# Sums of squares beside the stage before, and two weight tiles side by side, in a four-stage transformer forward pass

## The edit

- **`Sums`**: the squares of a norm are taken beside the stage that writes the residual. ACT squares feature group m as soon as DVE has written it (`Sums.act`), POOL adds groups 1 to 6 on to group 0 (`Sums.pool`, 48 adds in all), and PE has two products with ones instead of eight for each of X and C: one of POOL's sum, one of group 7's square. All six norms behind the first use it; in n2 only for X, C is summed as before (`pe_rest`).
- **`rstd_act`**: both logarithms ahead of both exponentials, with one table load between them; the load for the logarithms stands ahead of group 7's squares.
- **`products`**: an MLP's first two weight tiles run together: for each feature group the matmuls of tiles 0 and 1, X and C, go into two or four banks. Later tiles run as before. Tiles 0 and 1 are split during the stage before (at m = 4 and 5), for which their buffers lie at the end of the memory.
- In n2, gq's products stand ahead of C's sum. The splits of groups 0 and 1 stand in MLP 1's last half, at tile 62.
- PE no longer waits at six of its fences.

```diff
+    K.top = K.size - 4096
...
+class Sums:
+    def __init__(self, K, name, items, tmp, done):
+        self.K, self.name, self.items, self.tmp, self.done = K, name, items, tmp, done
+        self.acc = [K.row, K.sc.rearrange("p k j c -> p (k j c)")]
+    def at(self, m, j):
+        buf = self.tmp[(m * len(self.items) + j) % len(self.tmp)] if m else self.acc[j]
+        return buf[:, 0:self.items[j][1]]
+    def act(self, m):
+        K, s, name = self.K, self.K.act, self.name
+        if m == 7:
+            s.fine_ln()
+        for j, (x, n) in enumerate(self.items):
+            before = divmod(m * len(self.items) + j - len(self.tmp), len(self.items))
+            s.wait_ge(self.done(m, j), K.at(name, "added", *before) if before[0] > 0 else {})
+            s.e.activation(self.at(m, j), x[:, m, :], ACT.Square).then_inc(*s.up((name, "sq", m, j)))
+    def pool(self):
+        K, pool, name = self.K, self.K.pool, self.name
+        for m in range(1, 7):
+            for j, (x, n) in enumerate(self.items):
+                acc = self.acc[j][:, 0:n]
+                pool.wait_ge(K.at(name, "sq", m, j), K.at(name, "added", m - 1, j) if m > 1 else {})
+                pool.e.tensor_tensor(acc, acc, self.at(m, j), ADD).then_inc(*pool.up((name, "added", m, j)))
+    def pe(self):
+        K, pe, name = self.K, self.K.pe, self.name
+        for j, (x, n) in enumerate(self.items):
+            ps = K.bank(name, "ss", j)[:, 0:n]
+            pe.wait_ge(K.at(name, "added", 6, j))
+            pe.e.matmul(ps, K.ones, self.acc[j][:, 0:n], start=True, stop=False)
+            pe.wait_ge(K.at(name, "sq", 7, j))
+            pe.e.matmul(ps, K.ones, self.at(7, j), start=False, stop=True).then_inc(*pe.up((name, "ss", j)))
+def rstd_act(K, name, r, js):
+    s = K.act
+    s.fine_ln()
+    for j in js:
+        s.wait_ge(K.at(name, "ss", j))
+        s.e.activation(r[j], K.ps.of(name, "ss", j)[:, 0:r[j].shape[-1]], ACT.Ln, scale=1.0 / 1024,
+                       bias=K.eps[:, 0:1]).then_inc(*s.up(free(name, "ss", j)))
+    s.wait_ge(s.now())
+    s.ln_exp()
+    for j in js:
+        s.e.activation(r[j], r[j], ACT.Exp, scale=-0.5).then_inc(*s.up((name, "r", j)))
...
+    def roots(self, K):
+        s = K.act
+        s.wait_ge(*self.ready())
+        if self.sums:
+            rstd_act(K, self.key, self.r, range(self.summed))
+        for j in range(self.summed, len(self.items)):
+            self.squares(K, s, 0, j)
+            rstd_act(K, self.key, self.r, [j])
...
 def out0_act(K):
-    s, w = K.act, out0(K)
+    s, w, mlp = K.act, out0(K), Mlp(K, 0)
     w.act(1)
     s.wait_ge(K.at("cat", 0))
     cat_act(K, 4, 8)
-    for g in range(2, 4):
-        w.act(g)
+    for m in range(8):
+        if m in (0, 2):
+            w.act(2 + m // 2)
+        if m in (4, 5):
+            mlp.split_act(m - 4)
+        mlp.sums.act(m)
...
+        if m in (4, 5):
+            mlp.split_dve(m - 4)
...
+        self.sums.pe()
+        self.products((0, 1), [(t, pi) for t in range(2) for pi in range(len(self.items))])
+        for t in range(2, 64):
+            for pi in range(len(self.items)):
+                self.products((t,), [(t, pi)])
+    def products(self, tiles, outs):
+        K, pe, b = self.K, self.K.pe, self.b
+        half = tiles[0] // 8
+        hi, lo = (b.h, b.hid)[half % 2]
+        pe.wait_ge(*[K.at(*self.key("split", t)) for t in tiles])
+        banks = [K.bank(*self.key("out", t, pi)) for t, pi in outs]
+        for k in range(8):
+            pe.wait_ge(K.at(*self.key("h", k)) if half % 2 == 0 else K.at(*self.key("hid", half // 2, k)))
+            for (t, pi), ps in zip(outs, banks):
+                (x0, x1), (wh, wl) = b.parts[pi], b.W[t % 2]
+                ps = ps[:, 0:x1 - x0]
+                pe.e.matmul(ps, wh[:, k, :], hi[:, k, x0:x1], start=k == 0, stop=False)
+                pe.e.matmul(ps, wh[:, k, :], lo[:, k, x0:x1], start=False, stop=False)
+                mm = pe.e.matmul(ps, wl[:, k, :], hi[:, k, x0:x1], start=False, stop=k == 7)
+                if k == 7:
+                    mm.then_inc(*pe.up(self.key("out", t, pi), self.key("used", t)))
...
-    def act(self):
+    def act(self, sums, beside=None):
         K, s, b = self.K, self.K.act, self.b
-        for t in range(2):
-            self.split_act(t)
         self.norm_act()
         for t in range(64):
             half, m = divmod(t, 8)
             if t + 2 < 64:
                 self.split_act(t + 2)
             if half % 2:
+                if half == 7:
+                    if beside and m == 6:
+                        beside.act(0)
+                        beside.act(1)
+                    sums.act(m)
...
+            if beside and t == 62:
+                beside.dve(0)
+                beside.dve(1)
...
+    norm2(K).sums.pe()
     through(w.columns(0, "gq", 0, x, LAT, lambda k: K.at("n2", "h", k, 0), wide=True))
+    norm2(K).pe_rest(K)
...
-    w.act(22)
-    w.act(23)
+    for m in range(8):
+        if m in (0, 2):
+            w.act(22 + m // 2)
+        sums3(K).act(m)
...
+    for m in range(8):
+        last_sums(K).act(m)
...
-    pe.fence("out0")
+    pe.fence("out0", wait=False)
     Mlp(K, 0).pe()
-    pe.fence("mlp0")
+    pe.fence("mlp0", wait=False)
...
+    Mlp(K, 0).sums.pool()
     pool.fence("out0")
+    sums1(K).pool()
     pool.fence("mlp0")
```

More of the change, by code:

```diff
@@ L870, in dve @@
         v.wait_ge(*self.ready())
-        for j in range(len(self.items)):
+        for j in range(self.summed, len(self.items)):
             self.squares(K, v, 1, j)
@@ L892, in act @@
         s, key = K.act, self.key
-        s.wait_ge(*self.ready())
         for j, (h, x, n, s1, sh) in enumerate(self.items):
-            self.squares(K, s, 0, j)
-            ps, r = K.ps.of(key, "ss", j), self.r[j][:, 0:n]
-            s.wait_ge(K.at(key, "mm", 8 * j + 7))
-            s.fine_ln()
-            s.e.activation(r, ps[:, 0:n], ACT.Ln, scale=1.0 / 1024, bias=K.eps[:, 0:1]).then_inc(
-                *s.up(free(key, "ss", j)))
-            s.wait_ge(s.now())
-            s.ln_exp()
-            s.e.activation(r, r, ACT.Exp, scale=-0.5).then_inc(*s.up((key, "r", j)))
+            s.wait_ge(self.ready(j))
+            if j >= self.summed:
+                self.squares(K, s, 0, j)
+            rstd_act(K, key, self.r, [j])
             for k in range(8):
@@ L910, in dve @@
         v, key = K.dve, self.key
-        v.wait_ge(*self.ready())
         for j, (h, x, n, s1, sh) in enumerate(self.items):
-            self.squares(K, v, 1, j)
+            v.wait_ge(self.ready(j))
+            if j >= self.summed:
+                self.squares(K, v, 1, j)
             for k in range(9):
@@ L1820, in __init__ @@
         self.items = items[:len(self.b.parts)]
-        self.groups = [(m, pi) for m in range(8) for pi in range(len(self.items))]
+        tmp = self.b.sq if l == 0 else [K.a1.mixf[:, j * 512:j * 512 + 512] for j in range(3)]
+        self.sums = Sums(K, ("mlp", l), [i[0:2] for i in self.items], tmp, lambda m, j: K.at("mixed", l, m, j))
     def key(self, *a):
@@ L1957, in act, with dve @@
                     *s.up(self.key("hi", g), self.key("hid", half // 2, m)))
-    def dve(self):
+    def dve(self, beside=None):
         K, v, b = self.K, self.K.dve, self.b
-        for t in range(2):
-            self.split_dve(t)
         self.norm_dve()
@@ L3704, in pe_program @@
     rw_out_pe(K)
-    pe.fence("rw out")
+    pe.fence("rw out", wait=False)
     Mlp(K, 1).pe()
-    pe.fence("mlp1")
-    norm2(K).pe(K)
+    pe.fence("mlp1", wait=False)
     gla_in_pe(K)
@@ L3714, in pe_program @@
     merge_pe(K, gates)
-    pe.fence("merge")
+    pe.fence("merge", wait=False)
     router_pe(K)
@@ L3718, in pe_program @@
     experts_pe(K)
-    pe.fence("moe")
+    pe.fence("moe", wait=False)
     last_norm(K).pe(K)
@@ L3744, in act_program @@
     s.fence("rw out")
-    Mlp(K, 1).act()
+    Mlp(K, 1).act(sums2(K), b2(K))
     s.fence("mlp1")
-    for g in range(2):
-        b2(K).act(g)
     norm2(K).act(K)
@@ L3784, in dve_program @@
     v.fence("rw out")
-    Mlp(K, 1).dve()
+    Mlp(K, 1).dve(b2(K))
     v.fence("mlp1")
     block2_dve(K)
-    for g in range(2):
-        b2(K).dve(g)
     norm2(K).dve(K)
@@ L3826, in pool_program @@
     merge_pool(K)
+    sums3(K).pool()
     pool.fence("merge")
```

131 lines of the change are left out of this document (53 added, 78 removed).

## The program it belongs to

```python
def rms_norm(x, eps=NORM_EPS):
    xf = x.astype(jnp.float32)
    return (xf * lax.rsqrt(jnp.mean(xf * xf, axis=-1, keepdims=True) + eps)).astype(x.dtype)

def modulate(x, shift, scale):
    return rms_norm(x) * (1.0 + scale) + shift

def squared_relu_mlp(h, w1, w2):
    return jnp.square(jax.nn.relu(h @ w1)) @ w2
...
        x = x + gt_a * o_l
        x = x + gt_m * squared_relu_mlp(modulate(x, sh_m, sc_m), mlp_w1[layer], mlp_w2[layer])
```

## Baseline

| what | us |
|---|---|
| median of 3 runs | 4125.11 (4123.28 to 4126.02) |
| the profiled execution, its own time | 4130.89 |
| its span | 4129.1 |
| PE busy | 3723.4 (90%) |
| DVE busy | 1666.9 (40%) |
| ACT busy | 1194.4 (29%) |
| POOL busy | 279.6 (7%) |

### One profiled run, no edit

How to read it: one execution, slowest core, us unless ns; L and a number is a source line. 1 busy time by engine, 2 the same in 40 slices (tenths; PEclk the granted TensorE clock), 3 DMA queues, 4 the chain that set the end, 5 groups by cost and what they waited for, 6 DMA issues and landing times.

```text
span 4129.1 us, 70740 instructions
## 1 busy us (share of the span) xinstructions
PE 3723.4 (90%) x31272; PEld 2743.8 (66%) x31272; DVE 1666.9 (40%) x3265; ACT 1194.4 (29%) x2367; POOL 279.6 (7%) x464
## 2 busy tenths in 40 slices
PE   6999999899998897999999998899979799798886
PEld 2566467688886596888888887488857677542222
DVE  1253344433333532665665564344443364311112
ACT  2242132322222232544545444233333132200001
POOL 0000121000000001221221221000000000000000
PEclk9999999899999998999999999799989699899998
DMA  5293052111111110000000000222211022599996
GB/s 180 87 339 128 22 203 81 62 67 69 69 63 58 42 42 7 4 4 4 4 4 3 3 4 24 107 82 102 82 59 62 21 91 88 189 354 387 387 386 232
DMA packets 209521, 433.84 MB, mean 105 GB/s; under 512 B 4976, under 2 KB 5584, under 8 KB 208832
## 3 DMA queue, kind: packets, MB, share of 16 engines
q1 hardware_dynamic: 203952, 413.44, 27.8%
q0 software_dynamic: 5264, 15.87, 1.3%
HBM read 424.05 MB, written 5.24 MB: 104 GB/s over the span
## 4 chain that ended last, share of the span: by engine, by line
PE 75%; DVE 10%; DMA 6%; ACT 4%; SPq 4%; issue 1%; POOL 0%; DVEq 0%; ACTq 0%; POOLq 0%
PE ps L759 14%; PE ps L1851 7%; PE ps L1852 7%; PE ps L1853 7%; PE ps L2278 6%; PE ps L706 4%; SPq L193 4%; PE ps L3564 3%; PE ps L689 3%; DMA part<-in_wg 2%; DMA part<-in_wu 2%; PE ps L2268 2%; PE ps L939 1%; PE ps L833 1%; PE ps L2396 1%
## 5 line engine op out<-in xcount | busy, mean ns | idle before, releaser
L759 PE MATMUL ps<-part 128*128 128x512 f32 (+1 forms) x3312 | 625.5, 351 | 18.3 <-DVE part L1775 5.9
L759 PEld LDWEIGHTS ps<-part 128*128 128x128 f32 x3312 | 534.3, 193 | 110.3 <-issue 7.0
L1851 PE MATMUL ps<-part 128*128 128x512 f32 (+1 forms) x1536 | 549.7, 358 | 21.6 <-DVE part L1915 17.0
L1852 PE MATMUL ps<-part 128*128 128x512 f32 (+1 forms) x1536 | 547.4, 356 | 0.0
L1853 PE MATMUL ps<-part 128*128 128x512 f32 (+1 forms) x1536 | 546.7, 356 | 0.0
L3564 PE MATMUL ps<-part 128*64 128x512 f32 x1536 | 391.6, 630 | 65.1 <-DMA part<-in_wd 28.3
L2278 PE MATMUL ps<-part 64*64 64x64 f32 x10752 | 365.7, 220 | 20.2 <-DVE part L2557 12.3
L2278 PEld LDWEIGHTS ps<-part 64*64 64x64 f32 x10752 | 334.5, 135 | 49.7 <-DVE part L2557 17.3
L1874 DVE TENSOR_TENSOR part<-part 128x1024 fp32r<-128x1024 f32 x128 | 156.7, 1225 | 490.7 <-ACT part L1863 490.7
L1851 PEld LDWEIGHTS ps<-part 128*128 128x128 f32 x1536 | 292.4, 190 | 72.9 <-issue 15.5
L3564 PEld LDWEIGHTS ps<-part 128*64 128x64 f32 x1536 | 117.6, 144 | 320.2 <-issue 222.3
(11 more groups left out here) (425 smaller groups left out, 5052.8 us busy)
## 6 DMA issues: line engine op xcount, KB each, us to landing
part<-in_ada_w SPq DMA_DIRECT2D x36, 2048.0 KB, 9.0
part<-in_mlp_w SPq DMA_DIRECT2D x32, 2048.0 KB, 8.1
part<-in_wg SPq DMA_DIRECT2D x32, 2048.0 KB, 19.7
part<-in_wu SPq DMA_DIRECT2D x32, 2048.0 KB, 19.9
part<-in_wd SPq DMA_DIRECT2D x32, 2048.0 KB, 19.9
part<-in_b_in SPq DMA_DIRECT2D x8, 2048.0 KB, 8.1
part<-in_ab_w_in SPq DMA_DIRECT2D x7, 2048.0 KB, 9.0
part<-in_rkv SPq DMA_DIRECT2D x6, 2048.0 KB, 7.8
```

The costliest lines, as they stand in the source:

```text
L759: mm = pe.e.matmul(ps[:, j * n:j * n + n], lhs, rhs, start=k == ks[0] and i == 0, stop=k == ks[-1] and i == 2)
L1851: pe.e.matmul(ps, wh[:, k, :], hi[:, k, x0:x1], start=k == 0, stop=False)
L1852: pe.e.matmul(ps, wh[:, k, :], lo[:, k, x0:x1], start=False, stop=False)
```

## Expected

PE bounds the kernel (75% of the chain) and starves where a norm follows a stage. Six terms, 29.3 + 16.5 + 12.1 + 16.7 + 3.5 + 4.5 = 82.6 us, take the 4125.1 median to 4042; range 4028 to 4070.

## On the chip

The edit saved 1.7% of the run time.

The changed kernel takes 4057.51 us in the median (4 runs, 4046.88 to 4062.04), the kernel before 4125.57 (4123.28 to 4130.35). The ratio is 0.983, 95% interval 0.9809 to 0.9851. The forecast was 4042, with a range of 4028 to 4070: the direction and the range hold, and 15 us of the 83 are missing. The profiled execution took 4056.88 with a span of 4055.1; that is 74.0 less than the 4129.1 of before.

A forecast was written before the change was run, and what follows sets the result against it.

The forecast's parts named there:

- The chain of a norm: Last write to scaling: last square, ones-product, logarithm, table load, exponential take 4.5 us with X alone, 4.9 with X and C.
- The Trainium skill's drain: A drain of about 1.4 us on each table load, 2.66 in all; the gain some 8 us less, about 4051.
- MLP 0: Join of out0 and the first MLP: tile 2 starts at about 759.5 instead of 788.82, 29.3 us saved (18 to 31).
- The gap ahead of tile 2: In MLP 0, tile 2's split needs tile 0's late-released weight buffer, so PE waits 1.5 us where it waited for nothing.
- n1: Norm ahead of mixer 1: the same shorter chain, and what hangs on the norm's end moves with it; 16.5 us (15 to 17).
- MLP 1: Join to the second MLP, X alone: tile 2 starts at 2684.7, 12.1 us saved (5.5 to 15).
- small things: Squares moved from DVE, 48 Pool adds, ACT squares beside stages, dropped PE fences: no gain, 0 to 3 us lost.
- n2: Norm behind MLP 1: logarithm waits for Pool's load and scales, gq runs ahead of C's sum; 16.7 us (12 to 20).
- n3: Norm ahead of the experts: PE's next work waits for the router weights, landing at 3513.8; 3.5 us (2 to 7).
- Final norm: Last norm: Pool is late with six adds at 1.1 each, then two ones-products; 4.5 us saved (2.9 to 6).
- The clock: Rival: PE stays at 1.2 GHz through the paced stretches at the joins, 58 us saved, 4067; chance 0.07.
- The bubble: Rival: a 1.5 us wait repeats at each of the first eight tiles of both MLPs, 59 saved, 4067; chance 0.07.

The follow-up runs named there:

- e6: e2 with logarithm and exponential of X, then those of C, each behind a table load, as before the change: 4049.0 us.
- e10: e4 with the lag in MLP 1 only, router load first, four final-norm Pool adds, and 20 overwritten products ahead of each MLP's first product: 4032.9 us.
- e4: e2 with tile 1's products three feature groups behind tile 0's in both MLPs: 4040.2 us.
- e2: The changed kernel with the MLPs' weight buffers 16 columns lower, on a multiple of 128 bytes: 4044.0 us, ratio 0.9796.
- e9: e4 with the lag in MLP 1 only, router load first, four final-norm Pool adds, and other stages' buffers moved to multiples of 128 bytes: 4032.4 us.
- c1: The changed kernel run a second time, nothing changed: 4053.7 us.
- e3: The changed kernel with each MLP's first two weight tiles one after the other again: 4063.0 us, MLP 0 10.3 us longer.

## Afterwards

### Why the prediction was right, and where it was off

- **The chain of a norm** (4.5 and 4.9 us behind the last write): right, 4.7 and 4.65. The short price of a table load held, also under e6. The Trainium skill's drain ("ScalarE: Activation LUTs", "What ACT_TABLE_LOAD costs") would have put the sum at 4051, nearer to the measured time, but for a reason that no load in these traces shows.
- **MLP 0** (29.3): tile 2 starts 28.2 us behind C's write, forecast 29.2, so 30.3 saved, and the stretch 31.2. The gap ahead of tile 2 was 1.45, forecast 1.5. Off in its working, without harm: the sum counted 6 us at 1.2 GHz as a cost, the clock was back after 3 us, and with the clock kept up in e10 tile 0 ended no sooner.
- **n1** (16.5): C's first scaling stood 22.0 us behind C's write and now stands 5.2 behind it, 16.8 saved. The rest of mixer 1 gave 1.9 back, within its scatter.
- **MLP 1** (12.1): the join gave 11.5, then the stretch lost it. The gap ahead of tile 2 was in the sum; the **second fall of the clock** behind it, 1.6 us (tile 2 took 7.2 instead of 5.6; in e4, without the gap, no such loss), was not. The term that is missing altogether is the **place of the buffers**: "their buffers lie at the end of the memory" stood in the change, and I gave the move no price, not even a bound. It cost 9.9 us (e2), more than the 8.6 that are missing between the two traces. The "small things" (0 to 3 lost) were bounded by engine work only.
- **n2** (16.7): 16.7 up to the first read of gk, counted from the last write; the stage 18.5. The logarithm did wait for Pool's load of the scales, as the step said.
- **n3** (3.5): 4.3, and PE waited for the router's load, as the step said.
- **Final norm** (4.5): from the first of the eight writes to the first scaling it took 19.05 and takes 17.37: 1.7 saved, below the term's own range. The mis-sized step is Pool's add: 1.1 was the duration in another stage; here an add took 1.26 to 1.29, and the next began 0.14 later still, so that six took 8.34 instead of 6.6. The longer add too goes with the place of a buffer, by e9: 1.09 there. The ones-products took 3.75, just above the end of the bound (3.6), and Pool's first add came 0.3 later than counted. In the sum this was hidden by a gain in the experts' stage that nobody forecast, which is luck: behind a DMA wait of 3.5 us, the last 30 products of `wd` took 9.74 us before and 7.08 after, since the clock was at 0.50 for some 5 us before and at 1.00 after. In c1 they took 7.08 again, and in the other kernels, with the same code there, from 7.08 to 10.09. What decides it is not shown.

The rows, before and after:

```profile
4084.71 9.74 PE L3564 MATMUL ps<-part 128*64 128x512 f32 x30 [3.54 <-DMA part<-in_wd]
```

```profile
4015.00 7.08 PE L3642 MATMUL ps<-part 128*64 128x512 f32 x30 [3.48 <-DMA part<-in_wd]
```

- **The rivals.** The clock did stay down for only 3 to 6 us behind a restart, and it fell once more in MLP 1. The bubble came once in each MLP and didn't repeat. Behind tile 1, none of MLP 0's tiles ran at 1.2 GHz.

Sum: the terms together gave 82.6, the span fell by 74.0, and without the buffers' 9.9 it would have fallen by 84. The mechanisms were right, and the time was off by a cost that no engine's row shows as waiting. That the other misses cancel is in part luck: MLP 0, mixer 2, the experts and the start gave 7.8 us more than forecast, mixer 1 and the final norm 4.5 less.

### What to carry to other kernels

When a change moves a buffer that TensorE reads, compare the pitch from start to start of the products, not their durations or the busy share, which stay the same; put both operands on multiples of 128 bytes and see whether it falls. Look at the durations of Pool's adds in the same way. Where a product is paced by the passes that feed it, a faster clock does not bring its end forward (e10), and other work fits beside it (the second tile in MLP 0, 10.3 us by e3); where PE has a backlog, let the first buffer go early. And when a sum moves to another engine, price it by the time from start to start of that engine's back-to-back rows, not by their durations, and leave to PE what it can do meanwhile.
